# A two-layer decoder step: the recurrence stage rebuilt around 64x64 tiles, merged copies and a different split of the engines' work

## The chip, the cores and the metric

The kernel runs on one core of one Trainium2 chip. The metric is the device time of one execution in microseconds (us). A core has five engines with instruction streams of their own: TensorE (in the profile PE, its weight loads PEld), VectorE (DVE), ScalarE (ACT), GpSimd (POOL) and SyncE (SP), which here issues most of the transfers. They meet only at semaphores. A shorter time is better.

## The reference

One inference step of a trunk of two layers, for a prompt of 2048 tokens and eight samples of four tokens. Each layer normalizes, projects to 4224 columns, runs an RWKV-7 recurrence (8 heads of 64) on one part of the columns and differential attention on another, multiplies each by a SiLU gate, and projects back.

```python
def rwkv7_scan(S0, r, decay, k, v, a_vec, b_vec):
    def step(S, inp):
        r_t, w_t, k_t, v_t, a_t, b_t = inp
        sa = jnp.einsum('bhvk,bhk->bhv', S, a_t)
        S = S * w_t[:, :, None, :] + sa[..., None] * b_t[:, :, None, :] + v_t[..., None] * k_t[:, :, None, :]
        return S, jnp.einsum('bhvk,bhk->bhv', S, r_t)
...
def rwkv7_branch(...):
    xs = c + (shifted - c) * shift_mu
    r, k, v, xw, xa = jnp.split(xs, [W, 2 * W, 3 * W, 3 * W + DECAY_RANK], axis=-1)
    w = -jax.nn.softplus(-(decay_w0 + jnp.tanh(xw) @ decay_lora_b)) - 0.5
    decay = jnp.exp(-jnp.exp(w))
    a = jax.nn.sigmoid(iclr_a0 + xa @ iclr_lora_b)
    kk = heads(k * key_k)
    kk = kk / jnp.maximum(jnp.sqrt(jnp.sum(kk * kk, axis=-1, keepdims=True)), 1e-12)
    k = k * (1.0 + (a - 1.0) * key_a)
    y, S = rwkv7_scan(S0, r_h, d_h, k_h, v_h, -kk, kk * a_h)
    y = (y - mean) * rsqrt(var + GN_EPS) * lnx_w + lnx_b
    y = y + sum(r_h * k_h * bonus_r_k) * v_h
    return y * jax.nn.silu(gate), S
...
for l in range(DEPTH):   # layer: norm, projection, rwkv7_branch | attention, gates, projection, residual
```

The change is to how the kernel computes `rwkv7_branch` for the prompt. Projections, attention and the sample tokens are computed by the same code before and after.

## The kernel before

Each layer is four stages, one after the other, with all engines meeting at the end of each: the input projection, the recurrence, the attention, the output projection. Only the recurrence and a few instructions at its two ends are touched. The projection stage already does the recurrence's preparation of the first columns beside its own work.

**Units and slots.** The recurrence does not step token by token. It takes the 2048 tokens in 16 units of 128 (two chunks of 64 for each of 8 heads), and for each unit solves the triangular system that the 64 steps of a chunk form, by doubling: X grows through five levels (`LEVELS`, v = 0 to 4), each level being a product Y = N X (`y_made`, L749), a mask on VectorE that moves it to SBUF (L567), and two products of Y with X and with its transpose (`x_made`, L760 and L763), which ScalarE copies back to SBUF, X in L412 and the transpose XT in L414. Level v+1 can only start when level v has been copied back. To have something to do meanwhile, every engine works on several units in one slot, in an order written out by hand in its loop `for s in SLOTS`: in slot s the levels of unit s; for unit s-1 the products that give the new state and the output (`w_made` L782, `gq_made` L789, `z_local` L796 and L798, `z_made` L813, `out_state` L824, `out_tokens` L834); for unit s+1 the score matrices and the transposes (`scores` L769, `turned` L776, the first X L922 and L924); for unit s-2 the normalization of the output; for unit s-3 the mix with the gate; and for half unit s+3 the preparation: token shift, the two small projections for decay and rate (L716), the key's norm (L720, L725) and the bonus (L729). A full slot is one in which all of these units exist.

**Where the products run.** A 64x64 matmul uses one quarter of TensorE's 128x128 array: the half of the rows that its operands' partitions say and the half of the columns that its output's partitions say. `units` lists the 16 products of one step: four head columns c, two row halves h and j. In L749 and L760 the row half and the column half go through all four combinations. In L763 and L834 the column half is the same as the row half, so that two of the four quarters are used.

**Engines.** VectorE does the masks, the scores' masks (L572), the token shift (L497), the decay scan (L509), the elementwise products of the preparation (L512, L518, L520 among them), the state's update (L617) and the normalization with the gate (L584 to L611). L584 is the sum over the 64 values of each head, the first instruction of VectorE's slot, and serves here as the mark at which slots start. GpSimd does two instructions of eight columns in a slot (L701, L702). ScalarE copies products out of PSUM and does the exponentials and tanh. In the projection stage GpSimd splits weights (L2128 to L2131) and VectorE squares inputs (L2158).

## Time and profile before

| | us |
|---|---|
| Median of 3 executions | 4424.16 (4422.69 to 4432.13) |
| Profiled execution, whole | 4432.03 |
| Its span, first to last instruction | 4429.8 |
| Layer 0: projection, to | 801 |
| Layer 0: recurrence | 801 to 1325 (524; TensorE 463.90, VectorE 368.11, ScalarE 317.09, GpSimd 29.33 busy) |
| Layer 0: attention and output projection | 1325 to 2200 |
| Layer 1: projection, with the turn between the layers | 2200 to 3026 |
| Layer 1: recurrence | 3026 to 3526 (500; TensorE 435.97, VectorE 350.84, ScalarE 301.97, GpSimd 29.32 busy) |
| Layer 1: attention and output projection | 3526 to 4429.8 |

Over the whole span TensorE is busy 3996.1 us (90%), VectorE 2064.3 (47%), ScalarE 1592.3 (36%), GpSimd 600.7 (14%). A busy time is the sum of the instructions' durations on that engine; since matmuls overlap one another, a row of the timeline for a run of matmuls tells more by when the next row starts than by its own length. Stage limits are read to the microsecond from the timeline, where the engines meet.

### The profile page before, as it was taken

How to read it: one execution, taken by the hardware profiler on the slowest of the kernel's cores; microseconds unless marked ns; L12 is line 12 of the kernel's file. 1: busy time of each engine (PE TensorE's matmuls, PEld its weight loads, DVE VectorE, ACT ScalarE, POOL GpSimd, SP SyncE). 2: the span in 40 equal slices, each digit the busy share in tenths (PEclk: the TensorE clock that was granted, in tenths of full speed). 3: DMA queues.
4: the chain of work that ended last, by engine and by line, in shares of the span. 5: the costliest groups of instructions: out<-in, count | busy, mean ns of one | idle time of the engine just before them, and what ended most of it. 6: DMA issues, size and time to landing. Idle time of an engine off the chain costs nothing.

```text
span 4429.8 us, 113443 instructions
## 1 busy us (share of the span) xinstructions
PE 3996.1 (90%) x49138; PEld 3487.3 (79%) x49138; DVE 2064.3 (47%) x4531; ACT 1592.3 (36%) x3379; POOL 600.7 (14%) x346
## 2 busy tenths in 40 slices
PE   7999999899978888879989999998999698988798
PEld 7999999788865565558989999997888565655588
DVE  6111112677745555554241111136777455565465
ACT  3000001466645665552110000015666465665421
POOL 5222221000000000012032222210000000000111
PEclk9999999899989999988999999998999899999899
DMA  3111112111114354344221111221111242543532
GB/s 141 67 69 73 72 73 79 45 49 48 41 53 143 125 177 134 100 141 148 110 73 73 72 73 72 76 73 40 52 46 35 83 158 87 176 139 110 168 135 78
DMA packets 227844, 410.46 MB, mean 93 GB/s; under 512 B 32786, under 2 KB 136980, under 8 KB 214292
## 3 DMA queue, kind: packets, MB, share of 16 engines
q1 hardware_dynamic: 213236, 320.15, 22.4%
q10 hardware_dynamic: 14112, 83.07, 4.6%
q8 instruction: 388, 6.36, 0.6%
q14 instruction: 108, 0.88, 0.1%
HBM read 296.39 MB, written 106.76 MB: 91 GB/s over the span
## 4 chain that ended last, share of the span: by engine, by line
PE 68%; DVE 13%; ACT 7%; issue 4%; PEld 3%; DMA 2%; SPq 2%; POOL 1%; ACTq 0%; DVEq 0%; PEldq 0%; POOLq 0%
PE psum L2248 11%; PE psum L2251 11%; PE psum L2250 11%; PE psum L1416 5%; PE psum L1444 4%; PE psum L763 2%; PE psum L1432 2%; ACT arena L1228 2%; PE psum L1188 2%; PE psum L1750 2%; PE psum L1751 2%; PE psum L1752 2%; PE psum L834 1%; DVE arena L567 1%; PE psum L1180 1%
## 5 line engine op out<-in xcount | busy, mean ns | idle before, releaser
L2248 PE MATMUL psum<-x_hi,w_parts 128*128 128x416 f32 x2640 | 933.4, 354 | 42.6 <-POOL w_parts L2131 17.1
L2251 PE MATMUL psum<-x_hi,w_parts 128*128 128x416 f32 x2640 | 935.3, 354 | 0.0
L2250 PE MATMUL psum<-x_lo,w_parts 128*128 128x416 f32 x2624 | 918.5, 350 | 0.0
L2147 DVE TENSOR_TENSOR arena<-psum,arena 128x416 f32<-128x416 f32 x330 | 195.0, 592 | 1195.0 <-PE psum L2251 1190.6
L2248 PEld LDWEIGHTS psum<-x_hi,w_parts 128*128 128x128 f32 x2640 | 498.3, 189 | 52.6 <-POOL w_parts L2131 19.0
L2250 PEld LDWEIGHTS psum<-x_lo,w_parts 128*128 128x128 f32 x2624 | 495.0, 189 | 9.0 <-issue 0.6
L2251 PEld LDWEIGHTS psum<-x_hi,w_parts 128*128 128x128 f32 x2640 | 497.7, 189 | 3.4
L1324 DVE TENSOR_SCALAR_CACHE_REDUCE arena<-psum 128x512 f32<-128x512 f32 (+3 forms) x640 | 357.7, 607 | 298.5 <-PE psum L1416 159.6
L375 ACT ACTIVATE arena<-arena 128x256 f32<-128x256 f32 x16 | 8.0, 502 | 1328.2 <-POOL arena L2135 1328.2
L1444 PE MATMUL psum<-arena 128*128 128x128 f32 x2176 | 311.8, 285 | 64.1 <-ACT arena L1237 46.8
L1416 PE MATMUL psum<-arena 64*128 64x512 f32 (+3 forms) x1280 | 323.4, 609 | 41.3 <-DVE arena L1324 22.9
L1444 PEld LDWEIGHTS psum<-arena 128*128 128x128 f32 x2176 | 279.3, 199 | 78.3 <-issue 51.4
L1228 ACT ACTIVATE arena<-arena 128x128 f32<-128x128 f32 (+15 forms) x256 | 309.5, 1209 | 8.2 <-DVE arena L1330 8.2
L2128 POOL TENSOR_TENSOR w_parts<-arena 128x1024 fp32r<-128x1024 f32 (+1 forms) x68 | 130.7, 1922 | 1154.3 <-PE psum L2251 956.5
L1750 PE MATMUL psum<-m_hi,wo_parts 128*128 128x416 f32 x640 | 236.4, 369 | 34.8 <-DVE m_lo L1698 34.8
L1237 ACT ACTIVATE arena<-psum 128x512 f32<-128x512 f32 (+3 forms) x320 | 170.3, 532 | 249.8 <-PE psum L1432 249.8
L1432 PEld LDWEIGHTS psum<-ident,arena 128*128 128x128 f32 x1088 | 123.5, 146 | 160.1 <-DVE arena L1337 64.5
L1432 PE MATMUL psum<-ident,arena 128*128 128x128 f32 x1088 | 189.3, 292 | 64.6 <-DVE arena L1337 40.5
L1751 PE MATMUL psum<-m_lo,wo_parts 128*128 128x416 f32 x640 | 230.8, 361 | 0.0
L1752 PE MATMUL psum<-m_hi,wo_parts 128*128 128x416 f32 x640 | 229.8, 359 | 0.0
L1104 ACT ACTIVATE arena<-psum 128x512 f32<-128x512 f32 x256 | 155.3, 607 | 198.7 <-PE psum L1188 198.7
L1416 PEld LDWEIGHTS psum<-arena 64*128 64x128 f32 x1280 | 112.0, 199 | 144.2 <-issue 108.3
(341 smaller groups left out, 6485.8 us busy)
## 6 DMA issues: line engine op xcount, KB each, us to landing
arena<-in_cache_k SPq DMA_DIRECT2D x256, 256.0 KB, 2.8
arena<-in_cache_v SPq DMA_DIRECT2D x256, 256.0 KB, 3.0
out_proj_t<-arena ACTq DMA_DIRECT2D x60, 1040.5 KB, 4.1
arena<-in_w_in SPq DMA_DIRECT2D x66, 512.0 KB, 3.4
arena<-out_proj_t SPq DMA_DIRECT2D x96, 257.0 KB, 3.3
arena<-out_proj_t SPq DMA_DIRECT2D x24, 1024.0 KB, 6.1
x_res<-in_x SPq DMA_DIRECT2D x10, 1664.0 KB, 12.7
m_raw<-mixed_t SPq DMA_DIRECT2D x8, 1664.0 KB, 10.8
```

The costliest lines, as they stand in the source:

```text
L1228: e = act.activation(src, src, ACT.Exp, bias=nm[:, t % 2, a:a + 1], accum_out=l12[:, par(t), i, a:a + 1])
L1324: x_ = dve.tensor_scalar(dst, bank[2 * (J % 2) + a][:, 0:w], 0.125, NEG, ALU.mult, ALU.max, accum_out=mxp[:, t % 2, a, j:j + 1])
L1416: mm = pe.matmul(bank[2 * (J % 2) + a][:, 0:w], kq[h % 2][hs(a), 0, i * P:(i + 1) * P], kq[h % 2][hs(a), 1, j * GRP:j * GRP + w], start=Tr ...
L1432: mm = pe.transpose(bank[4][:, c * P:(c + 1) * P], S0[:, t % 3, k * P:(k + 1) * P], ident[:, :])
L1444: mm = pe.matmul(bank[5][:, 0:P], PT_[:, G % 4, c, :], vtok[:, k, :], start=(k == 0), stop=(k == i))
L1750: pe.matmul(bank[q % 3][:, 0:TG], wh, mh, start=(k == 0), stop=False)
L1751: pe.matmul(bank[q % 3][:, 0:TG], wh, ml, start=False, stop=False)
L1752: mm = pe.matmul(bank[q % 3][:, 0:TG], wl, mh, start=False, stop=(k == KT - 1))
L2147: dve.tensor_tensor(ost[:, b % 2, 1 + g * TG:1 + (g + 1) * TG], bank[PB[q % 7]][:, 0:TG], RSTD[:, cols(g)], ALU.mult).then_inc(p_ev, 1)
L2248: pe.matmul(bank[PB[q % n]][:, 0:TG], w_hi[:, b % 3, k, :], x_hi[:, g, k, :], start=(k == 0), stop=False)
L2250: pe.matmul(bank[PB[q % n]][:, 0:TG], w_hi[:, b % 3, k, :], xl, start=False, stop=False)
L2251: mm = pe.matmul(bank[PB[q % n]][:, 0:TG], w_lo[:, b % 3, k, :], x_hi[:, g, k, :], start=False, stop=(k == KT - 1))
```

## The change

Both layers' recurrence is rewritten; what it computes is the same. The main pieces, with the names of the code after:

- X and its transpose lie in one buffer `XX`; the last product of a level is written next to the first in PSUM banks 0 and 1, and one copy of 1024 columns (L435 after) takes both. `wu_out` and `gq_out` are merged in the same way. The next level's first product waits for the whole copy.
- Products whose row half equalled the column half are written so that all four quarters occur: `x_made`'s second product, `out_tokens` (with `out_state`), `w_made`, `out_turned`.
- The two small projections, which stood in two places of the slot with a ScalarE step between them, are issued in one place, their four matmuls alternating between row halves and going to two banks.
- The transposes of a unit (`turned`: 8 transposes of 128x128 each time) become `turned_av` and `turned_bk`, with half-height transposes and, for the half that has to change sides, 64x64 products with a unit matrix.
- GpSimd takes six operations on two 128x512 tensors per slot that VectorE did (the six products below, the bonus an addition): kf, K and R of the preparation, the gate, the bonus and the mix; the gate's addition is an instruction of its own there. The mean is folded into the centring.
- The order on every engine is new. `w_made` stands at the end of the unit's own slot, not in the next one. On SyncE the store of the mixed output comes first in the slot, then the gate, the raw columns and the small projections' columns.

```diff
         AMV, VT, KK = cv(2, 8, P), cv(3, 8, CH), cv(3, 8, CH)
-        X, XT, Yp = cv(2, 8, CH), cv(2, 8, CH), cv(8, CH)
+        XX, Yp = cv(2, 2, 2, 4, CH), cv(8, CH)
         WU, GQ = cv(8, P), cv(2, 4, P)
-        mix, yc, ysb = cv(2, 4, P), cv(4, P), cv(4, P)
...
+        def rwkv_scalar(act):
+
+            def x_out(u, v):
+                xT.wait(act, u, v + 1)
+                if v < NL - 1:
+                    xA.inc(act.activation(XX[:, u % 2].rearrange("p s x c k -> p (s x c k)"), both(0), ACT.Copy))
+                else:
+                    xA.inc(act.activation(XX[:, u % 2, :, 0], pair(0, 0), ACT.Copy))
+
+            def wu_out(t):
+                wT.wait(act, t)
+                wA.inc(act.activation(WU.rearrange("p u k -> p (u k)"), both(4), ACT.Copy))
+
+            def gq_out(t):
+                gT.wait(act, t)
+                gA.inc(act.activation(GQ.rearrange("p j c k -> p (j c k)"), both(4), ACT.Copy))
+
...
+        def key_blend(eng, m):
+            blend_a.wait(eng, m)
+            xk_v.wait(eng, m)
+            kf_g.inc(eng.tensor_tensor(prep_of(m).kf[:, :, :], prep_of(m).tw[:, :, :], prep_of(m).xk[:, :, :], ALU.mult))
...
+        def rates_r(eng, m):
+            exp_a.wait(eng, m)
+            xr_v.wait(eng, m)
+            r_g.inc(eng.tensor_tensor(q4(RA[m // 2 % 3][:, m % 2 * 2:m % 2 * 2 + 2, 0, :]), q4(prep_of(m).xr), E[:, :, :, 1:CH + 1], ALU.mult))
+
+        def rates_k(eng, m):
+            expi_a.wait(eng, m)
+            kf_g.wait(eng, m)
+            k_g.inc(eng.tensor_tensor(Kf[m // 2 % 2][:, m % 2 * 2:m % 2 * 2 + 2, :], prep_of(m).kf[:, :, :], prep_of(m).Ei[:, :, :], ALU.mult))
...
+                smB.wait(dve, n)
+                ntD.inc(dve.tensor_tensor(BS[:, n % 3, :, 2, :], BS[:, n % 3, :, 2, :], eye2[:, :].unsqueeze(1).to_broadcast([P, 8, CH]), ALU.add))
+
+            def x_first(n):
+                ntD.wait(dve, n)
+                for h in range(2):
+                    for j in range(2):
+                        i_ = dve.tensor_tensor(XX[hs(h), n % 2, h ^ j, 0], BS[hs(j), n % 3, 4 * h:4 * h + 4, 2, :], mX1[hs(j), :].unsqueeze(1).to_broadcast([CH, 4, CH]), ALU.mult)
+                x0D.inc(i_)
...
-                fW.inc(dve.scalar_tensor_tensor(mix[:, r % 2, :, :], sg[:, :, :], 0.5, ysb[:, :, :], ALU.mult, ALU.mult))
-                fW.close()
+            def centred(q):
+                yAll.wait(dve, q)
+                sum_v.inc(dve.tensor_reduce(st(0), ypair, AX.X, ALU.add))
+                sum_v.wait(dve, q)
+                yc_v.inc(dve.scalar_tensor_tensor(ych, wide(st(0)), -1.0 / CH, ypair, ALU.mult, ALU.add))
```

```diff
         def rwkv_gpsimd(pool):
+
+            def mix_out(r):
+                sg_g.wait(pool, r)
+                y2_g.wait(pool, r)
+                stored.wait(pool, r - 2)
+                mix_g.inc(pool.tensor_tensor(mix[:, r % 2, :, :], sg[:, :, :], ysb[:, :, :], ALU.mult))
+
+            def root(q):
+                var_v.wait(pool, q)
+                eps_g.inc(pool.tensor_scalar(fst[:, 2, :], fst[:, 1, :], GN_EPS, 1.0, ALU.add, ALU.mult))
+                eps_g.wait(pool, q)
+                pow_g.inc(pool.tensor_tensor(fst[:, 3, :], fst[:, 2, :], mhalf[:, 0:8], ALU.pow))
+
+            def gated(q):
+                tg_a.wait(pool, q)
+                sg1_g.inc(pool.tensor_scalar(sg[:, :, :], sg[:, :, :], 1.0, 0.5, ALU.add, ALU.mult))
+                sg1_g.wait(pool, q)
+                sg_g.inc(pool.tensor_tensor(sg[:, :, :], sg[:, :, :], gate[:, :, :], ALU.mult))
+
+            def bonus_added(r):
+                ys_a.wait(pool, r)
+                bv_v.wait(pool, odd(r))
+                y2_g.inc(pool.tensor_tensor(ysb[:, :, :], ysb[:, :, :], bv[r // 2 % 4][:, :, r % 2 * P:r % 2 * P + P], ALU.add))
+
             for s in SLOTS:
-                u, t, n, q, r, m, lt = roles(s)
-                if q is not None:
-                    fV.wait(pool, q, F_VAR)
-                    fP.link(pool, q, pool.tensor_scalar(fst[:, 2, :], fst[:, 1, :], GN_EPS, 1.0, ALU.add, ALU.mult))
-                    fP.inc(pool.tensor_tensor(fst[:, 3, :], fst[:, 2, :], mhalf[:, 0:8], ALU.pow))
-                    fP.close()
-
-        def prep_tensor(pe, m, k):
+                if unit(s - 3):
+                    mix_out(s - 3)
+                if unit(s - 2):
...
+        def loras_made(pe, m):
+            lin_a.wait(pe, m // 2)
+            bv_v.wait(pe, m - 1)
+            for c in range(2):
+                for a in range(2):
+                    mm = pe.matmul(b2(2 + a)[:, c, :], lwp[hs(a), m % 2 * 2 + c, :], lin[hs(a), :], start=True, stop=True)
+                    if c:
+                        (zw_t, za_t)[a].inc(mm)
```

```diff
+            turn = lambda v, h, j: h ^ j if v % 2 else h
 
             def y_made(u, v):
                 if v == 0:
-                    ntD.wait(pe, u, 1)
-                    x0A.wait(pe, u, 1)
-                    mvA.wait(pe, u, 1)
+                    x0A.wait(pe, u)
                 else:
                     xA.wait(pe, u, v)
                 for c, h, j in units:
-                    mm = pe.matmul(b8(h)[at(h, j), c, :], BS[hs(j), u % 3, ix(c, h), 2, :], X[hs(j), u % 2, ix(c, h), :], start=True, stop=True)
+                    mm = pe.matmul(b8(j)[hs(turn(v, h, j)), c, :], BS[hs(j), u % 3, 4 * h + c, 2, :], XX[hs(j), u % 2, turn(v - 1, h, j), 1, c, :], start=True, stop=True)
                 yT.inc(mm)
 
             def x_made(u, v):
                 yV.wait(pe, u, v + 1)
-                if v:
-                    xtA.wait(pe, u, v)
-                else:
-                    x0D.wait(pe, u, 1)
                 if v < NL - 1:
                     for c, h, j in units:
-                        mm = pe.matmul(b8(h)[hs(j), 4 + c, :], XT[at(h, j), u % 2, ix(c, h), :], Yp[at(h, j), ix(c, h), :], start=True, stop=True)
-                    xT.inc(mm)
+                        a = turn(v, h, j)
+                        pe.matmul(b8(a)[hs(j), 4 + c, :], XX[hs(a), u % 2, turn(v - 1, h, j), 0, c, :], Yp[hs(a), 4 * j + c, :], start=True, stop=True)
                 for c, h, j in units:
-                    mm = pe.matmul(b8(2)[at(h, j), ix(c, h), :], Yp[at(h, j), ix(c, h), :], XT[at(h, j), u % 2, ix(c, h), :], start=True, stop=True)
-                xtT.inc(mm)
+                    a = turn(v, h, j)
+                    mm = pe.matmul(b8(a)[hs(turn(v + 1, h, j)), c, :], Yp[hs(a), 4 * j + c, :], XX[hs(a), u % 2, turn(v - 1, h, j), 0, c, :], start=True, stop=True)
+                xT.inc(mm)
...
+                scores(n, Kf, scK)
+
+            def turned_av(n):
+                smK.wait(pe, n)
+                for c in range(4):
+                    pe.transpose(b8(6)[:, c, :], RA[n // 2 % 3][hs(0), c, 1, n % 2 * P:n % 2 * P + P], ident[hs(0), hs(0)])
+                    for j in range(2):
+                        pe.matmul(b8(7)[hs(1 - j), c, :], RA[n // 2 % 3][hs(1), c, 1, toks(n, j)], ident[hs(1), hs(1)], start=True, stop=True)
+                for c in range(4):
+                    for h in range(2):
+                        mm = pe.transpose(b8(6 + h)[:, 4 + c, :], Vf[n // 2 % 2][hs(h), c, n % 2 * P:n % 2 * P + P], ident[hs(h), hs(h)])
+                avT.inc(mm)
+
+            def turned_bk(n):
+                avA.wait(pe, n)
+                for k, src in enumerate((Bf, Kf)):
                     for c in range(4):
-                        mm = pe.transpose(b4(g)[:, c, :], src[:, c, n % 2 * P:n % 2 * P + P], ident[:, :])
-                made.inc(mm)
-                made.close()
+                        for h in range(2):
+                            mm = pe.transpose(b8(6 + h)[:, 4 * k + c, :], src[n // 2 % 2][hs(h), c, n % 2 * P:n % 2 * P + P], ident[hs(h), hs(h)])
+                bkT.inc(mm)
...
             def w_made(t):
+                xA.wait(pe, t)
+                ys_a.wait(pe, t - 2)
                 for c, h, j in units:
-                    mm = pe.matmul(b4(4 + h)[hs(j), c, :], XT[at(h, j), t % 2, ix(c, h), :], AMV[at(h, j), t % 2, ix(c, h), :], start=True, stop=True)
+                    a = across(h, j)
+                    mm = pe.matmul(b4(4 + h)[hs(j), c, :], XX[hs(a), t % 2, h, 0, c, :], AMV[hs(a), t % 2, 4 * h + c, :], start=True, stop=True)
                 wT.inc(mm)
...
             def out_tokens(t):
-                ySt.wait(pe, t, 1)
-                ySt.close()
+                ySt.wait(pe, t)
                 for k in range(2):
                     for c, h, j in units:
-                        i = ix(c, h)
+                        i = 4 * h + c
                         lhs, rhs = (BS[hs(j), t % 3, i, 1, :], WU[hs(j), i, CH:P]) if k else (SK[hs(j), t % 3, i, 0, :], VT[hs(j), t % 3, i, :])
-                        mm = pe.matmul(b8(6 + h)[hs(j), c, :], lhs, rhs, start=False, stop=(k == 1), skip_group_check=True)
+                        mm = pe.matmul(b8(6 + h)[hs(across(h, j)), c, :], lhs, rhs, start=False, stop=(k == 1), skip_group_check=True)
                 yAll.inc(mm)
-                yAll.close()
 
             def out_turned(q):
-                fV.wait(pe, q, F_YN)
-                if q:
-                    fA.wait(pe, q - 1, FA_YS)
-                for c in range(4):
-                    mm = pe.transpose(b4(4)[:, c, :], yc[:, c, :], ident[:, :])
-                fT.inc(mm)
-                fT.close()
+                yn_v.wait(pe, q)
+                if unit(q + 1):
+                    zV.wait(pe, q + 1)
+                else:
+                    ys_a.wait(pe, q - 1)
+                for c, h, j in units:
+                    a = across(h, j)
+                    mm = pe.matmul(b8(4 + j)[hs(h), c, :], yc[hs(a), 4 * h + c, :], ident[hs(a), hs(a)], start=True, stop=True)
+                yt_t.inc(mm)
...
+                if unit(s + 1):
+                    x_first(s + 1)
+                if main(s + 3):
+                    bonus_made(pe, s + 3)
+                if unit(s):
+                    w_made(s)
```

The order of the instructions, first on TensorE in a full slot of layer 0, from the products of the new state to the next level. Before, in that stretch (L776 is `turned`, L760 and L763 `x_made`, L813 `z_made`, L720 the key's sums, L749 `y_made`):

```order
L796 MATMUL psum<-arena 64x64 x16
L798 MATMUL psum<-arena 64x64 x16
L776 MATMUL psum<-ident,arena 128x128 x8
L760 MATMUL psum<-arena 64x64 x16
L763 MATMUL psum<-arena 64x64 x16
L813 MATMUL psum<-arena,ident 64x64 x8
L813 MATMUL psum<-arena 64x64 x8
L720 MATMUL psum<-arena 128x2 x4
L749 MATMUL psum<-arena 64x64 x16
```

After, the same stretch (L831 is `y_made`, L910 and L912 `z_local`, L839 and L842 `x_made`, L925 `z_made`, L867 and L869 the first of four pairs of `turned_av`):

```order
L831 MATMUL psum<-arena 64x64 x16
L910 MATMUL psum<-arena 64x64 x16
L912 MATMUL psum<-arena 64x64 x16
L839 MATMUL psum<-arena 64x64 x16
L842 MATMUL psum<-arena 64x64 x16
L925 MATMUL psum<-arena,ident 64x64 x8
L925 MATMUL psum<-arena 64x64 x8
L867 MATMUL psum<-ident,arena 128x64
L869 MATMUL psum<-ident,arena 64x64 x2
```

The transposes stood between `z_local` and the level's products; now they stand behind the first state product, and alternate between an operation on one row half with 128 columns out and two on 64.

GpSimd, at the end of the projection and the first slot with a normalization. Before, in every slot two instructions (L701, L702), with the projection's last rows ahead of them:

```order
L2129 TENSOR_TENSOR arena<-arena 128x1024
L2131 TENSOR_TENSOR w_parts<-arena,w_parts 128x1024
L2135 MEMSET arena 128x8
L701 TENSOR_SCALAR arena<-arena 128x8
L702 TENSOR_TENSOR arena<-arena,mhalf 128x8
```

After, a full slot (L728 `mix_out`, L732 and L734 the root, L738 and L740 the gate, L543 kf, L560 K, L745 the bonus, L555 R):

```order
L732 TENSOR_SCALAR arena<-arena 128x8
L734 TENSOR_TENSOR arena<-arena,mhalf 128x8
L738 TENSOR_SCALAR arena<-arena 128x512
L740 TENSOR_TENSOR arena<-arena 128x512
L543 TENSOR_TENSOR arena<-arena 128x512
L560 TENSOR_TENSOR arena<-arena 128x512
L745 TENSOR_TENSOR arena<-arena 128x512
L555 TENSOR_TENSOR arena<-arena 128x2x256
L728 TENSOR_TENSOR arena<-arena 128x512
```

Six operations on two 128x512 tensors (five products and the bonus's addition) and one with scalars stand where nothing stood; each waits at its semaphore in this order.

## Rows read from the trace of the kernel before

**Rows 1.** Windows: us, busy PE, PEld, DVE, ACT, POOL, clock, DMA, GB/s.

```profile
801.00:877.20 76.20, 68.58 (x1749) 58.74 (x1749) 54.45 (x106) 45.83 (x101) 0.00 (x0) 0.84 0.14 41
877.20:1217.60 340.40, 315.34 (x10139) 280.41 (x10133) 264.63 (x511) 226.48 (x493) 20.17 (x22) 0.99 0.16 45
1217.60:1298.30 80.70, 67.29 (x2507) 62.12 (x2502) 36.66 (x66) 37.41 (x73) 5.50 (x6) 0.98 0.20 58
1298.30:1325.00 26.70, 12.69 (x294) 10.63 (x286) 12.37 (x21) 7.37 (x16) 3.66 (x4) 0.71 0.11 31
```

**Rows 2.** The timeline of VectorE, L584: start us, us, engine, line, operation.

```profile
877.22 0.68 DVE L584 TENSOR_REDUCE arena<-psum 128x8 f32<-128x512 f32 x1
...
1217.57 0.68 DVE L584 TENSOR_REDUCE arena<-psum 128x8 f32<-128x512 f32 x1
```

**Rows 3.** The waits of TensorE, 877 to 1218 us: total us, times, longest.

```profile
PE psum L763 <- DVE arena L567: 10.5, 10, 1.4
PE psum L760 <- DVE arena L567: 3.9, 13, 0.4
PE psum L725 <- DVE arena L526: 3.7, 9, 0.4
PE psum L749 <- ACT arena L487: 3.0, 12, 0.2
```

**Rows 4.** The timeline of TensorE inside one slot, 1012 to 1016 us.

```profile
1012.64 0.65 PE L798 MATMUL psum<-arena 64*64 64x64 f32 x32
1013.22 1.09 PE L776 MATMUL psum<-ident,arena 128*128 128x128 f32 x8
1014.68 0.69 PE L760 MATMUL psum<-arena 64*64 64x64 f32 x32 [0.37 <-DVE arena L567]
1015.20 1.10 PE L763 MATMUL psum<-arena 64*64 64x64 f32 x32
1016.13 0.57 PE L813 MATMUL psum<-arena,ident 64*64 64x64 f32 x14
```

**Rows 5.** The same timeline, L716 and L834 with the row that follows each.

```profile
1005.78 1.13 PE L716 MATMUL psum<-arena 64*128 64x256 f32 x4
1006.84 0.69 PE L749 MATMUL psum<-arena 64*64 64x64 f32 x32
...
1027.98 2.02 PE L834 MATMUL psum<-arena 64*64 64x64 f32 x62
1029.79 0.27 PE L922 MATMUL psum<-ident,arena 64*64 64x64 f32 x2
```

**Rows 6.** The same timeline in the attention stage, L1416 and the row after.

```profile
1648.19 1.13 PE L1416 MATMUL psum<-arena 64*128 64x512 f32 x4
1649.25 0.66 PE L1432 MATMUL psum<-ident,arena 128*128 128x128 f32 x4
```

**Rows 7.** The lines view of VectorE, 877 to 1218 us: busy us, mean ns.

```profile
L512 DVE TENSOR_TENSOR arena<-arena 128x512 f32<-128x512 f32 x11 | 7.6, 691 | 4.8 <-ACT arena L406 4.8
...
L518 DVE TENSOR_TENSOR arena<-arena 128x512 f32<-128x512 f32 x11 | 7.0, 639 | 0.0
```

**Rows 8.** The lines view by form of ScalarE, whole span, line 1237.

```profile
L1237 ACT ACTIVATE arena<-psum 128x512 f32<-128x512 f32 x224 | 133.4, 596 | 231.5 <-PE psum L1432 231.5
...
L1237 ACT ACTIVATE arena<-psum 128x256 f32<-128x256 f32 x32 | 12.2, 383 | 6.1 <-PE psum L1432 6.1
```

**Rows 9.** The timeline of GpSimd in the first projection.

```profile
5.64 1.04 POOL L2129 TENSOR_TENSOR arena<-arena 128x512 f32<-128x512 f32 x1
...
18.20 3.55 POOL L2129 TENSOR_TENSOR arena<-arena 128x1024 f32<-128x1024 f32 x1
```

**Rows 10.** The timeline of VectorE in the first projection, L2158.

```profile
20.03 2.61 DVE L2158 TENSOR_TENSOR sq_even<-sq_even 128x832 f32<-128x832 f32 x1
...
48.40 1.02 DVE L2158 TENSOR_TENSOR sq_odd<-sq_odd 128x832 f32<-128x832 f32 x1
```

942 lines of the change are left out of this document (455 added, 487 removed).

## The prediction

> **What bounds the kernel now.** I read the stages first, then the recurrence slot by slot, then what TensorE waits for in it. The change touches only the recurrence, twice. In layer 0 the stage falls into a start, eleven full slots, three slots without preparation, and a tail [rows 1]. VectorE's L584 opens slot 2 at 877.22 and slot 13 at 1217.57, so eleven full slots take 340.35 us, 30.94 each [rows 2]. In them TensorE is busy 315.34 of 340.40 us at a granted clock of 0.99, VectorE 264.63, ScalarE 226.48 and GpSimd 20.17 [rows 1]. TensorE therefore sets the slot, less what it waits: four waits, 10.5 + 3.9 + 3.7 + 3.0 = 21.1 us, come from VectorE's masks (L567), its reciprocal (L526) and a late copy (L487) [rows 3]: 1.92 us a slot. So two things can make a slot shorter: less time on TensorE's products, and these waits. The reader is to see in the timeline that products on four quarters and on two differ: L760's 32 records (16 products) take 0.52 us to the next row's start, L763's, on two, 0.93 [rows 4].
>
> **TensorE's products, per full slot.** (a) L763, five levels: 1015.20 to 1016.13 is 0.93; on four quarters as L760, 1014.68 to 1015.20, 0.52 [rows 4]. -0.41 x 5 = -2.05. (b) L834 has 32 products on two quarters, 1027.98 to 1029.79, 1.81 [rows 5]; at 2 x 0.52, -0.77. (c) The small projections: L716 takes 1005.78 to 1006.84, 1.06, for two 256-column products on one row half [rows 5], twice a slot. Alternating between row halves they should take the time of one: in attention, four records of 512 columns on 64 rows also take 1.06 [rows 6]. -1.06. (d) The transposes, L776: eight in 1.09 [rows 4], twice. `turned_bk` has 16 half-height ones; between a slot's 64x64 step of 16 (0.52) and no gain (1.09) I take 0.65, -0.44. `turned_av` alternates four times between one operation with 128 columns out and two with 64. The trace has no such alternation. If the shapes overlap as equal ones do, it saves 0.2; if at each of the eight changes the overlap with the next is lost (L760's row lasts 0.69 and the next begins after 0.52, so 0.17 [rows 4]), it costs 8 x 0.17 - 0.2 = +1.2. I take +0.5, the middle, since no row is nearer to one end. (e) `out_turned`, 16 small products (0.52) for four of L776's kind (half of 1.09): nothing. Sum: -2.05 - 0.77 - 1.06 - 0.44 + 0.5 = -3.82.
>
> For (d) the Trainium skill, page "TensorEngine Tiling (Array Packing)", section "Key Properties", says that changing the tiling mode, and not only the tile, drains TensorE. By that rule `turned_av` would stand at +1.2 and the slot 0.7 us above my sum; no row of before shows the change of mode often enough to settle it.
>
> **The waits.** The 1.92 us stand behind VectorE's order and load. Six operations of 0.64 to 0.69 us leave VectorE [rows 7], 4.1 us of its 24.06 per slot (264.63 / 11), and its masks are placed earlier in the new order, so I let all four go. Three new ones come. First, the merged copy: a ScalarE copy of 512 columns takes 596 ns and one of 256 383 [rows 8], so 1024 take about 596 + 2 x 213 = 1022. The next level's Y waits for all of it, not for the first 0.60; five times 0.43 is 2.1 at most, none if other products fill the time. In each level one or two other steps of 0.5 to 1.1 us stand between, so I take 0.3. Second, GpSimd: 512 elements took 1.04 there against 0.68 on VectorE [rows 7, 9], so six take 6.2 of a slot, and with the scalar addition and what it does now about 9: not a bound. But beside GpSimd VectorE's 832 elements took 2.61 where alone 1.02 [rows 10], and GpSimd's 1024 took 3.55 where two of 1.04 would do [rows 9]: both wait for each other. If half of VectorE's work reads two SBUF operands, some 40% of the 6.2 us meets it, 2.5 us of stretch; between none and all of it reaching TensorE I take a fifth, 0.5, as VectorE now idles a fifth of the slot. Third, R is now the last of GpSimd's slot, behind the bonus, which waits for ScalarE's scaled output; every second slot the scores of the next begin with R. Behind that wait on TensorE stand `x_made` and the small projections, so VectorE and ScalarE too. I count it inside the 0.5, and up to 1 us more in the range. Net: -1.92 + 0.3 + 0.5 = -1.12.
>
> SyncE's new order puts the mix's store ahead of three loads; the store waits for GpSimd's mix, early in its slot, and the loads feed work one to three slots later, so I cost it at nothing. If that cover failed, the token shift would come late and VectorE idle in its place. `w_made` only changes place. The four partial first-X products on VectorE are one instruction more than before, shorter than L518's 0.64 [rows 7]; I count half of that, 0.3, in its load and nothing on the path.
>
> **The sum.** A full slot: 30.94 - 3.82 - 1.12 = 26.0, 4.9 less. Eleven: 53.9. The start of 76.2 us [rows 1] holds two slots with the five levels but only part of the rest, 4 each: 8. Slots 13 to 15, 80.7 us [rows 1], have (a), (b), (d) and (e), no small projections: 2.5 each, 7.5. The tail, 26.7 us [rows 1], waits on single chains: 1. Together 70.4, and the second layer runs the same loop: 141. The profiled execution took 4432.03, so it would take 4291. It lies 7.9 above the median of the three, 4424.16; the same 141 off the median gives 4283, which I forecast. Each microsecond of a full slot is worth 70.4 / 4.9 x 2 = 28.7 us. A slot of 25.3 to 27.3 gives 4263 to 4320, the forecast's own range.
>
> **The rivals.** *More than that.* Shape changes cost nothing (-0.2 instead of +0.5) and the collisions stay off TensorE's path (0.5 not paid): slot 24.8, saving 6.1, 175 us, 4249; with the copy hidden too, 24.5, 4240. For it: GpSimd's products fall where VectorE has other work with one operand in PSUM. Against it: nothing in this trace shows such shape changes free.
>
> *VectorE becomes the bound.* Each GpSimd operation holds VectorE for its whole length; from the point where that is more than VectorE's idle time, VectorE sets the slot. VectorE would be busy 24.06 - 4.1 + 0.3 = 20.3, plus 6.2 = 26.5; it idles 30.94 - 24.06 = 6.9 us per slot, partly for TensorE, and with TensorE 3.8 faster 3.1 remain: 29.6. Saving 1.3, 37 us, 4387. For it: 2.61 against 1.02 [rows 10]. Against it: only a part of VectorE's instructions meets one of GpSimd's.
>
> The Trainium skill, page "SBUF — State Buffer", section "Who interferes with whom", states this as a rule: a VectorE instruction with two SBUF inputs contends with a GpSimd instruction that reads SBUF, and whoever issues first has the shared port for its whole instruction. The 2.61 and 3.55 agree with it; by it VectorE's masks and score masks, with one operand in PSUM, are free of the lock.
>
> *Slower: TensorE is bound by the number of its instructions, not by the array.* The new slot has more of them: 16 half transposes for 8, 16 small products for 4, two of 64 for one of 128, so 976 records for 920. If what TensorE takes in is the limit, the mean of before, 10139 records in 340.4 us [rows 1], 29.8 per us, is the ceiling, and 976 take 32.8 us: 1.8 more than 30.94. Eleven slots and the rest in proportion, 26 us a layer, 52 in all: 4476. For it: that mean is held over eleven slots, in which TensorE waits 1.92 us of 30.94. Against it: L760's 32 records in 0.52 us [rows 4] are 62 per us, so the ceiling is not there within a step. It decides from the point where no stretch as long as a slot exceeds 31.5 records per us (976 / 30.94).
>
> *No change*: a chain through ScalarE takes the place of TensorE, the slot staying at 30.9. ScalarE has 226.48 / 11 = 20.6 of work in a slot, and merging removes a few fixed parts, so this needs waits that add up to the 4.9 exactly; only a small chance.
>
> **How the numbers follow.** Forecast 0.58, more than that 0.14, VectorE bound 0.13, slower by instruction count 0.10, no change 0.05. The first three are faster: 0.85. Slower 0.10, same 0.05; 0.2% or 9 us is about what a measurement of this kernel tells from no change. The range holds the first three cases, with 4240 lowered by 30, one microsecond a slot, since the start runs at a clock of 0.84 [rows 1] and may gain more; its upper end is 4395, a quarter of a microsecond a slot above the second rival: 4210 to 4395.
>
> **What would show it.** After, the second product of `x_made` should take 0.52 to its next row, `out_tokens` 1.0, the small projections 1.1 in one group; VectorE's masks should no longer stand as releaser of TensorE's longest waits. (d) is right if `turned_av` takes 1.3 to 1.9. Wrong if it takes over 2. If VectorE's elementwise lines with two SBUF operands rise from 0.68 to over 1 us, and TensorE waits for L567's successor over 1 us a slot, the second rival is true. If the waits on TensorE name GpSimd's R ahead of the scores, the third new wait is larger than counted. Slots between 30.9 and 33 with no wait and no longer steps would show the instruction count. The forecast is wrong if a full slot is above 27.3 or below 25.3.

## The result: a sixth of the forecast, because TensorE's instructions did not come fast enough

The changed kernel takes 4400.6 us (median of 6 executions, 4391.5 to 4407.0), the kernel before 4422.3 on the same chip (6 executions): a ratio of 0.9952, interval 0.9936 to 0.9968. It is faster, by about 22 us and not by 141, and lies above the forecast's range. Its profiled execution took 4400.49 us (span 4398.7), 31.5 less than that of before; layer 0 gave 12.5 of them, up to the attention's first product (1331.00 before, 1318.46 after). By the same product of layer 1 (3523.56 and 3499.45) 24.1 are gained; the other 7 lie behind it, in stages that the change leaves alone.

The same windows as in [rows 1], now between the changed kernel's marks, the first sum of the output in each slot (L644 after, L584 before; [rows 2]); columns as there:

```profile
801.00:868.65 67.65, 58.77 (x1750) 49.17 (x1751) 51.01 (x95) 39.57 (x78) 12.35 (x9) 0.86 0.16 44
868.65:1195.65 327.00, 286.33 (x10698) 251.20 (x10697) 253.37 (x447) 209.09 (x404) 106.07 (x96) 0.97 0.17 47
1195.65:1282.85 87.20, 62.21 (x2720) 54.69 (x2724) 36.13 (x59) 34.93 (x55) 21.91 (x21) 0.99 0.17 51
```

| layer 0 | before | after | gain | forecast |
|---|---|---|---|---|
| start, to the first mark | 76.2 | 67.65 | 8.6 | 8 |
| eleven full slots | 340.35 | 327.00 | 13.4 | 53.9 |
| three slots without preparation | 80.7 | 87.20 | -6.5 | 7.5 |
| from there to the attention's first product | 32.7 | 35.6 | -2.9 | 1 |

A full slot went from 30.94 to 327.00 / 11 = 29.73 us, where 26.0 was forecast. TensorE is busy 286.33 of 327.00 us, 41 us idle, where before it was 25 of 340. What it waits for has changed entirely. TensorE's waits in these slots (total us, times, longest), for comparison with [rows 3]:

```profile
PE psum L842 <- issue: 12.1, 9, 1.8
PE psum L944 <- issue: 7.5, 4, 2.1
PE psum L889 <- issue: 5.8, 4, 1.6
PE psum L887 <- issue: 4.2, 3, 2.1
...
PE psum L842 <- DVE arena L618: 0.8, 3, 0.3
```

The masks (L618 after, L567 before) held TensorE 14.4 us before and 1.3 now (0.8, and 0.5 in a row of L839). In their place stand waits on "issue": TensorE waits for nothing that the profile shows. All such rows of this view add up to 37.3 us in 33 waits, 3.4 a slot. They fall in the middle of a step: a run of equal products stops for up to 2.1 us and goes on, with no semaphore between. In the kernel before, the same view had four such rows, 3.0 us in all. Two of them, from the stretch of [rows 3]:

```profile
PE psum L813 <- issue: 1.9, 2, 1.2
PE psum L763 <- issue: 0.7, 1, 0.7
```

Where they fall is seen by counting. TensorE's timeline after, from one such gap to the next (the number behind x is the records):

```profile
1001.76 0.64 PE L912 MATMUL psum<-arena 64*64 64x64 f32 x29 [0.57 <-issue]
1002.22 0.22 PE L839 MATMUL psum<-arena 64*64 64x64 f32 x1
1002.23 0.23 PE L912 MATMUL psum<-arena 64*64 64x64 f32 x3
1002.28 0.58 PE L839 MATMUL psum<-arena 64*64 64x64 f32 x28
1002.69 0.22 PE L842 MATMUL psum<-arena 64*64 64x64 f32 x1
1002.69 0.23 PE L839 MATMUL psum<-arena 64*64 64x64 f32 x3
1002.75 0.58 PE L842 MATMUL psum<-arena 64*64 64x64 f32 x28
1003.15 0.22 PE L925 MATMUL psum<-arena,ident 64*64 64x64 f32 x1
1003.16 0.23 PE L842 MATMUL psum<-arena 64*64 64x64 f32 x3
1003.21 0.58 PE L925 MATMUL psum<-arena,ident 64*64 64x64 f32 x14
1003.62 0.22 PE L925 MATMUL psum<-arena 64*64 64x64 f32 x1
1003.64 0.22 PE L925 MATMUL psum<-arena,ident 64*64 64x64 f32 x1
1003.68 0.64 PE L925 MATMUL psum<-arena 64*64 64x64 f32 x15
1005.66 0.27 PE L867 MATMUL psum<-ident,arena 64*128 64x64 f32 x1 [1.34 <-issue]
```

From L912 up to the row ahead of L867 there are 29 + 1 + 3 + 28 + 1 + 3 + 28 + 1 + 3 + 14 + 1 + 1 + 15 = 128 records. Each is a pair of a weight load and a product, so 256 instructions. The page's list of DMA queues has one for instructions, q8; before and after:

```profile
q8 instruction: 388, 6.36, 0.6%
...
q8 instruction: 402, 6.59, 0.6%
```

402 packets with 6.59 MB are 16.4 KB each, and 16.4 KB over 256 instructions are 64 bytes. The counts fit TensorE's records: the changed kernel has 50930 in its whole execution, 397.9 times 128, the kernel before 49138, 383.9 times; each has 4 packets more than that. So a gap stands where one packet of instructions, a block from here on, has been used up and the next has not come.

The trace also has the time of every packet on q8, and it shows this directly. The block that begins at 1001.76 is followed by a packet from 1002.88 to 1004.35; the gap ahead of L867 ends 1.31 us after that, at 1005.66; the next packet starts 1.14 us later, at 1006.80. In the eleven slots 29 "issue" waits are longer than 0.3 us. Every one of them ends 1.25 to 1.61 us after the end of a packet, and the next packet starts 1.04 to 1.70 us after the wait has ended. So a packet is fetched only when the block before it has begun.

### The profile page after: what moved, and what is told of

Read it like the earlier page. It is cut to its first block and busy times, and to the rows that moved or that the text cites. A ratio compares the mean times of both kernels' runs of the same rounds, so it can differ in the third digit from the quotient of the medians.

```text
span 4398.7 us, 117089 instructions
## 1 busy us (share of the span) xinstructions
PE 3913.2 (89%) x50930; PEld 3402.2 (77%) x50930; DVE 2026.8 (46%) x4351; ACT 1542.2 (35%) x3123; POOL 846.6 (19%) x558
## 3 DMA queue, kind: packets, MB, share of 16 engines
q8 instruction: 402, 6.59, 0.6%
## 5 line engine op out<-in xcount | busy, mean ns | idle before, releaser
L2334 PE MATMUL psum<-x_hi,w_parts 128*128 128x416 f32 x2640 | 933.4, 354 | 41.3 <-POOL w_parts L2214 17.1
```

Source lines behind the costliest of these rows:

```text
L2334: pe.matmul(bank[PB[q % n]][:, 0:TG], w_hi[:, b % 3, k, :], x_hi[:, g, k, :], start=(k == 0), stop=False)
```

## The experiments

Theory F, formed from these gaps: TensorE's instructions are fetched in blocks of 128 pairs, and a fetch takes 3.4 to 4 us whatever the block holds; where the array would do a block faster, it waits. Rival A: the array and the known waits set the slot, and the gaps come from something else. Rivals from the prediction: GpSimd holds VectorE. All experiments are edits of the changed kernel. Ratios are to the kernel before, measured beside each on the same chip.

**A run with nothing to wait for** (e1_feed_run).

```diff
+            if l == 0:
+                for i in range(400):
+                    for j in range(2):
+                        for h in range(2):
+                            pe.matmul(b8(j)[hs(h), i % 8, :], ident[hs(j), hs(j)], ident[hs(j), hs(j)], start=True, stop=True)
+                for i in range(200):
...
+                            pe.matmul(b4(j)[hs(h), i % 4, :], ident[hs(j), hs(j)], ident[hs(j), :], start=True, stop=True)
             for s in SLOTS:
```

> The changed kernel, with two runs of products ahead of layer 0's recurrence, while TensorE waits for nothing: 1600 products of 64x64 on 64 columns over all four quarters (3200 records), then 800 on 128 columns (1600 records). Their results are not used. Theory F (feed): TensorE's instructions arrive in blocks of 128 pairs of load and product, about 3.3 to 4 us apart, so that no stretch longer than what is stored ahead can exceed 32 to 38 records per us. Then the first run starts at about 62 records per us (32 in 0.52 us), falls after some hundred records to 32 to 38, with gaps that wait for nothing, one every 128 records, and takes 75 to 95 us; the second needs only 30 per us and has no gaps, about 52 us. Rival A (array): the gaps in the changed kernel have another cause and the array sets the time; the first run keeps 62 records per us and takes 52 us, as does the second.

TensorE's timeline of it: the start of the first run (L962), some twenty rows like its last two left out, and the second (L966):

```profile
798.37 5.17 PE L962 MATMUL psum<-ident 64*64 64x64 f32 x253 [3.82 <-SPq L108]
804.51 2.09 PE L962 MATMUL psum<-ident 64*64 64x64 f32 x128 [0.98 <-issue]
808.24 2.09 PE L962 MATMUL psum<-ident 64*64 64x64 f32 x128 [1.64 <-issue]
...
888.00 7.29 PE L966 MATMUL psum<-ident 64*64 64x128 f32 x250
...
903.31 24.83 PE L966 MATMUL psum<-ident 64*64 64x128 f32 x896 [0.29 <-issue]
```

And the first run's start and what follows its first gap, in the windows view (us, busy PE, PEld, DVE, ACT, POOL, clock, DMA, GB/s):

```profile
798.37:801.10 2.73, 2.73 (x102) 2.73 (x105) 1.24 (x2) 2.50 (x6) 0.00 (x0) 0.50 0.17 48
804.51:887.83 83.32, 48.10 (x2945) 45.02 (x2944) 0.00 (x0) 0.00 (x0) 0.00 (x0) 1.00 0.02 5
```

253 recorded pairs, about two blocks of 128, go without a gap in 5.17 us; in the first 2.73 us of them the granted clock is 0.50, so that they are 48.9 per us and not the 62 that was expected. From then on each 128 take 2.09 us and are followed by a gap of 1.36 to 1.93: a period of 3.45 to 4.0. The run takes 89.5 us in all, and in the second row 2945 records in 83.32 us are 35.3 per us, at the full clock and with the DMA engines at 2%. The second run, 1600 records with twice the columns, hardly gaps (0.29 us): its blocks need 3.5 to 3.7 us by themselves (24.83 / 896 x 128, 7.29 / 250 x 128). It took 46 us instead of the expected 52. So the ceiling is there without the recurrence and its waits, and only one block is held ahead of the one that runs. The period adds up from the packets' times: in this run the next packet starts 1.12 us after a block's first product, lasts 0.99, and 1.38 us after its end the next block begins (medians of 24 gaps), 3.5 together.

**Part of the change undone: more array time, fewer instructions** (e2_two_quarters).

```diff
-   mm = pe.matmul(b8(6 + h)[hs(across(h, j)), c, :], lhs, rhs, ...)          # out_tokens, and out_state alike
+   mm = pe.matmul(b8(6 + h)[hs(j), c, :], lhs, rhs, ...)
...
-   for c, h, j in units:                                                     # out_turned
-       a = across(h, j)
-       mm = pe.matmul(b8(4 + j)[hs(h), c, :], yc[hs(a), 4 * h + c, :], ident[hs(a), hs(a)], start=True, stop=True)
+   for c in range(4):
+       mm = pe.transpose(b4(4)[:, c, :], yc.rearrange("p (c h) v -> p c (h v)", h=2)[:, c, :], ident[:, :])
```

> The changed kernel with one part undone: the output's products (out_tokens) run on two quarters again and out_turned is four 128x128 transposes instead of sixteen 64x64 products; the mean is an instruction of its own again. TensorE's array has 0.8 us more work in a slot (1.81 for 1.0), its instruction stream 28 records less of 976. Theory F (feed): the slot is records over 32.8 per us (976 in 29.73 us), so it falls by 0.85 to 28.9 us and the whole by about 25 us against the changed kernel's 4400. Rival A (array): the slot grows by 0.8 us and the whole by about 23 us.

Eleven full slots:

```profile
872.40:1189.77 317.37, 293.15 (x10404) 257.33 (x10407) 253.84 (x457) 209.95 (x405) 104.70 (x96) 0.98 0.17 48
```

317.37 / 11 = 28.85 us a slot, 0.88 less; the whole 4366.3, ratio 0.9885 [0.9865, 0.9905]. TensorE's busy time is 7 us more than in the changed kernel and the time 10 us less. Rival A has the wrong sign. `out_tokens` on four quarters together with `out_turned` as sixteen products, as placed here, cost more than they gave; the 28 records less all come from `out_turned`, and the edit doesn't try the two apart.

**The same instructions, less array time** (e3_av_grouped).

```diff
                 for c in range(4):
-                    pe.transpose(b8(6)[:, c, :], RA[...][hs(0), c, 1, ...], ident[hs(0), hs(0)])
                     for j in range(2):
                         pe.matmul(b8(7)[hs(1 - j), c, :], RA[...][hs(1), c, 1, toks(n, j)], ident[hs(1), hs(1)], start=True, stop=True)
                 for c in range(4):
+                    pe.transpose(b8(6)[:, c, :], RA[...][hs(0), c, 1, ...], ident[hs(0), hs(0)])
+                for c in range(4):
```

> The changed kernel with turned_av in another order: its eight 64x64 products first and then the twelve half-height transposes, so that the shape changes once and not eight times; the number of instructions is the same. In the changed kernel it takes 2.25 us where nothing stops it. Theory F (feed): turned_av falls to 1.2 to 1.5 us, but the slot stays within 0.2 us of 29.73 and the whole within 6 us, as gaps take what is gained. Rival A (array): the slot falls by about 0.9 us and the whole by 25 us or more.

turned_av's first product and the step that follows it, on the timeline, and the full slots:

```profile
1027.11 0.27 PE L868 MATMUL psum<-ident,arena 64*64 64x64 f32 x1
...
1028.42 0.46 PE L831 MATMUL psum<-arena 64*64 64x64 f32 x15
```

```profile
867.79:1184.86 317.07, 272.85 (x10698) 242.92 (x10697) 253.86 (x447) 209.56 (x404) 107.57 (x96) 0.99 0.17 49
```

turned_av falls from 2.25 to 1.31 us as both expected. But the slot falls too, to 28.82, as rival A said; the ratio is 0.9896 [0.9879, 0.9914]. Theory F in its first form, a mere count, failed here. The mended form, made after this result and with e1: a slow block cannot lend its time to a fast one, since only one block is held ahead, so each block takes the longer of its own array time and its fetch. turned_av has 44 records that took 2.25 us, far over their share of a block; by the mended form its block was bound by the array and gained, while the fast blocks of 64x64 products did not. The rows allow it: TensorE is busy 13.5 us less in the eleven slots and the time falls by 9.9, while the waits on "issue" rise from 37.3 to 43.0. This was theory B in the next experiments.

**Instructions that use no array** (e4_after_more).

> The changed kernel with 54 empty instructions more per slot on TensorE, two behind each step; they use no array. Theory F (feed): 54 instructions are 27 pairs, at 32.8 pairs per us 0.8 us a slot, so 30.5 us and about 25 us more on the whole. Rival A (array): an empty instruction costs only its place in the sequencer, and the slot stays within 0.2 us of 29.73, the whole within 6 us.

This one told nothing of what it was made for: the empty instructions were dropped when the program was built, q8 has 402 packets as without them. It is a second measurement of the changed kernel, on the chip of e1 to e3: 4387.0 us, 0.9943 [0.9926, 0.9961], 327.07 us for the eleven slots. e2 and e3 lie 21 and 18 us under it.

**Fewer instructions and less array time** (e5_z_fold): z_made's product of a unit matrix with the state goes, VectorE adds the unit matrix to G.

```diff
+   giV.inc(dve.tensor_tensor(GQ[:, :, :, 0:CH]..., GQ[:, :, :, 0:CH]..., eye2..., ALU.add))
...
-   for k in range(2):
-       for c in range(4):
-           for h in range(2):
-               mm = pe.matmul(b8(4 + j)[hs(h), c, :], GQ[hs(h), j, c, 0:CH] if k else ident[hs(h), hs(h)], Z[...], ...)
+   for c in range(4):
+       for h in range(2):
+           mm = pe.matmul(b8(4 + j)[hs(h), c, :], GQ[hs(h), j, c, 0:CH], Z[...], ...)
```

> The changed kernel, with z_made's products of a unit matrix with the state (32 records a slot) left out; VectorE adds the unit matrix to G instead, one instruction more of 128x512. 944 records for 976, and TensorE's array has 0.95 us less. Theory B (blocks): TensorE's instructions come in blocks of 128 pairs, only one block ahead, and each block takes the longer of its own products and one fetch of 3.4 to 4 us; the slot falls about in proportion to the records, 29.73 x 944/976 = 28.8, at most to 28.5, and the whole by about 27 us against the changed kernel (ratio to the kernel before 0.988). Rival A (array alone): 28.8 too. If VectorE or GpSimd set the slot, it stays at 29.7 or grows by 0.7.

```profile
865.27:1181.73 316.46, 277.05 (x10336) 241.08 (x10326) 259.64 (x457) 209.11 (x404) 106.58 (x96) 0.97 0.17 48
```

28.77 a slot, ratio 0.9871 [0.9849, 0.9893]. Both theories expected 28.8, so this doesn't tell them apart. It shows that VectorE's additional instruction (6 us more busy) did not take the gain away.

**GpSimd's six operations back on VectorE** (e6_gp_back): `key_blend`, `rates_k`, `rates_r`, `gated`, `bonus_added` and `mix_out` are called in VectorE's loop instead.

> The changed kernel with the six operations on two 128x512 tensors, and the gate's addition, given back to VectorE; GpSimd keeps the two instructions of eight columns. TensorE's stream is untouched. Theory B (blocks): VectorE has about 4.5 us more of 29.7, still under the slot, and the slot stays within 0.5 us of 29.73, the whole within 15 us of the changed kernel. Rival G (GpSimd holds VectorE, and this holds TensorE): the slot falls by 0.5 us or more. Rival V (what was gained came from VectorE's relief): the slot goes back to 30.9 or above, ratio 1.0 or more.

```profile
871.63:1202.77 331.14, 285.88 (x10753) 250.75 (x10755) 265.97 (x521) 211.06 (x405) 20.18 (x22) 0.97 0.16 46
```

30.10 a slot, the whole 0.9951 [0.9933, 0.9970], the same as the changed kernel. So neither did the move bring the gain, nor did the two engines' holding each other take it. VectorE's busy time is only 12.6 us more for the eleven slots, though it does 74 instructions more: beside GpSimd its others had been longer (below).

**All together, and the version that keeps four quarters** (e7_all, e8_all_four). e7 is e2 + e3 + e5, and the first X is turned by eight half-height transposes instead of sixteen products:

```diff
-   for c, h, j in units:
-       pe.matmul(b8(across(h, j))[hs(j), 4 + c, :], XX[hs(h), n % 2, across(h, j), 0, c, :], ident[hs(h), hs(h)], ...)
+   for c in range(4):
+       for h in range(2):
+           pe.transpose(b8(h)[:, 4 + c, :], x0(n)[hs(h), c // 2, c % 2, :, :].rearrange("p j k -> p (j k)"), ident[hs(h), hs(h)])
```

> The changed kernel with four parts rewritten: out_tokens on two quarters with full transposes (28 records less, 0.8 us more array time), turned_av grouped (no record, 0.9 us less), the unit matrix folded into G (32 less, 0.95 us less), and the first X turned by eight half-height transposes instead of sixteen products (24 less, some 0.2 us less). 892 records. Theory B (blocks): 892/128 = 7.0 blocks at 3.75 to 3.9 us, a slot of 26.1 to 27.2, the whole 75 to 105 us under the changed kernel, ratio to the kernel before 0.970 to 0.978; and faster than the version that keeps out_tokens on four quarters (e8). Rival A (array alone): 29.73 + 0.8 - 0.9 - 0.95 - 0.2 = 28.5, and slower than e8 by 0.8 us a slot.

> As e7, but with out_tokens on four quarters and out_turned as sixteen products, as in the changed kernel: 920 records, 0.8 us less array time than e7. Theory B (blocks): 920/128 = 7.2 blocks at 3.75 to 3.9 us, 27.0 to 28.0 a slot, 0.5 to 0.9 us above e7. Rival A (array alone): 27.7, 0.8 us below e7.

The eleven full slots of e7, then of e8:

```profile
868.88:1170.18 301.30, 270.26 (x9814) 236.88 (x9816) 257.59 (x467) 209.82 (x405) 103.55 (x96) 1.00 0.18 51
```

```profile
864.23:1171.20 306.97, 266.03 (x10122) 232.72 (x10120) 259.15 (x457) 208.59 (x403) 105.50 (x96) 0.97 0.17 50
```

e7: 27.39 a slot, 4308.3 us, 0.9756 [0.9734, 0.9777], the fastest version here. Its slot is 0.2 above the expected 26.1 to 27.2. e8: 27.91, 4328.9, 0.9806 [0.9784, 0.9828]. The version with more array time (0.8 us a slot by the expectation, 0.4 by the busy times) and 28 fewer records is faster by 20 us, as theory B said and against rival A. Over these versions, the records recorded in eleven slots by their time:

| kernel | records per us | us a slot |
|---|---|---|
| before | 10134 / 340.35 = 29.8 | 30.94 |
| changed | 10698 / 327.00 = 32.7 | 29.73 |
| e2_two_quarters | 10404 / 317.37 = 32.8 | 28.85 |
| e3_av_grouped | 10698 / 317.07 = 33.7 | 28.82 |
| e5_z_fold | 10336 / 316.46 = 32.7 | 28.77 |
| e6_gp_back | 10753 / 331.14 = 32.5 | 30.10 |
| e8_all_four | 10122 / 306.97 = 33.0 | 27.91 |
| e7_all | 9814 / 301.30 = 32.6 | 27.39 |

Slots from 27.4 to 30.1 us, and 32.5 to 33.7 records per us in all; before, with waits of its own, it stayed under that.

One more thing differs between these versions, the granted clock. In the eleven slots of layer 0, and then of layer 1, it stood at 0.50 for 17.1 and 13.7 us in the changed kernel, 10.2 and 13.7 in e2, none and 13.7 in e7, 20.5 and 27.3 in e8. Half the clock costs at most half of such a time. So the clock may be 3.4 us of the 18.7 that e2 gains on the changed kernel in both layers' slots, where rival A expected 17.6 more. But it may be as much as the 16.8 by which e7 leads e8 there: that rival A's lead for e8 did not come is shown, how much of e7's lead is the feed's is not.

**GpSimd again, with the feed relieved** (e9_all_gp_back: e7 with e6's edit).

> The version with 892 records (e7_all), with the six operations and the gate's addition given back from GpSimd to VectorE. In the changed kernel that move was worth nothing that could be measured. Theory B2 (VectorE had slack only because the feed of TensorE's instructions held the slot at 29.7): with slots of 27.2 VectorE's load, about 25 to 26 us of instructions and waits in order, now tells, and this version is 0.5 to 2 us a slot slower than e7, 15 to 60 us on the whole, ratio 0.980 to 0.990. Rival N (the move never mattered): within 6 us of e7, ratio 0.975 to 0.977.

4331.2 us, 0.9807 [0.9785, 0.9828], 23 us over e7: 0.3 a slot in layer 0 (304.68 for e7's 301.30) and 2.1 in layer 1 (by the marks 29.0 for 26.9). So the move to GpSimd is worth something once TensorE's instructions hold the slot less; for the changed kernel itself e6 shows no gain on the whole. e9 and e7 were measured on different chips, and the 23 us are also the difference of their ratios.

**The last slot** (e10_loads_later). In the changed kernel the last slot's output products stop for 5 us; TensorE's timeline:

```profile
1275.88 0.68 PE L944 MATMUL psum<-arena 64*64 64x64 f32 x30
1281.59 1.23 PE L944 MATMUL psum<-arena 64*64 64x64 f32 x34 [5.03 <-issue]
```

The packet that it waits for starts 7.23 us after the one before it, at 1279.18. In that time the attention's first loads run, with the DMA engines busy to 0.98 (windows view, columns as above):

```profile
1276.00:1282.00 6.00, 0.97 (x54) 0.83 (x49) 0.00 (x0) 1.99 (x5) 2.18 (x2) 0.88 0.98 331
```

```diff
-                if s == NU - 1:
+                if s == NU:
                     attn_ahead(sp, l)
```

> The changed kernel, with the attention's first loads (two of 1 MB) issued one slot later, behind the last unit's levels. In the changed kernel the last slot has a gap of 5.0 us in layer 0 and 3.7 in layer 1 in the middle of out_tokens that waits for nothing, while the loads run. Theory D (the loads delay the fetch of TensorE's instructions): both gaps fall under 2 us and the stage ends 3 to 6 us sooner in each layer, if the attention does not wait for the later loads. Rival C (the gap is the usual one of a block): the gaps stay at 3 us or more, and the time stays within 4 us of the changed kernel's or grows, as the attention starts later.

The gap is gone: no "issue" wait over 1.6 us stands in the last three slots of either layer, and in layer 0 no two packets start more than 4.5 us apart there. The last three slots of layer 0:

```profile
1209.23:1288.74 79.51, 61.06 (x2712) 53.81 (x2713) 35.93 (x59) 34.69 (x54) 19.84 (x20) 1.00 0.09 24
```

The last three take 79.51 instead of 87.20; in layer 1, where the gap had been 3.65, the marks give 80.3 instead of 81.6. From slot 13 to the attention's first product the stage is 12.0 us shorter than in the changed kernel's profile in layer 0 and 4.1 in layer 1; against e4, the same program profiled again, 5.8 and 2.2. Expected were 3 to 6. So large loads delay the fetch of instructions. Without the gap the three slots are 1.2 us under the 80.7 of before, though, and not 7.5: the gap is not all that went wrong there. The whole is 0.9907 [0.9874, 0.9940], its interval just overlapping the changed kernel's; this profiled execution had slower full slots (30.25, at a mean clock of 0.94), ahead of the place of the edit, so its sum is no measure of the edit.

## Why the prediction was wrong

What bounds the kernel: right for before, TensorE with four waits on VectorE and ScalarE. The steps one by one, on the timeline after, each with the row that follows:

```profile
1015.56 1.11 PE L944 MATMUL psum<-arena 64*64 64x64 f32 x64
1016.55 0.29 PE L887 MATMUL psum<-ident,arena 64*64 64x64 f32 x2
...
1024.24 1.14 PE L779 MATMUL psum<-arena 64*128 64x256 f32 x8
1025.46 0.70 PE L831 MATMUL psum<-arena 64*64 64x64 f32 x31
...
1027.00 0.69 PE L839 MATMUL psum<-arena 64*64 64x64 f32 x32
1027.52 0.65 PE L842 MATMUL psum<-arena 64*64 64x64 f32 x32
1027.98 0.83 PE L904 MATMUL psum<-arena 64*64 64x128 f32 x20
...
1034.87 0.27 PE L867 MATMUL psum<-ident,arena 64*128 64x64 f32 x1
...
1037.12 0.69 PE L831 MATMUL psum<-arena 64*64 64x64 f32 x32
```

- (a) x_made's second product takes 1027.52 to 1027.98, 0.46 (forecast 0.52): right. (b) out_tokens takes 0.99 (1.04): right. (c) the two small projections 1.22 (1.06, and no second group): right but for 0.16. (d) turned_bk takes 0.64 (0.65), 979.91 to 980.55: right. turned_av takes 2.25, from 1034.87 to 1037.12, where 1.09 + 0.5 was forecast: 0.66 too little, near the upper bound of +1.2, and over the 2 that the prediction named as the sign that (d) is wrong. The Trainium skill, page "TensorEngine Tiling (Array Packing)", section "Key Properties", had said that a change of mode drains TensorE. The trace agrees: in e3, with seven changes fewer, turned_av is 0.94 us shorter, 0.13 each. I took the middle between the two.
- The waits: the masks' went as forecast, 14.4 to 1.3 us; TensorE does not wait for R ahead of the scores in any row. The merged copy holds TensorE in no row of the full slots; it does in the slots without preparation (below).
- By these the slot would be 26.0 + 0.66 + 0.16 = 26.8. It was 29.73. The step that failed is the sum itself, that a slot is TensorE's products and its waits on other engines: a third term, the supply of instructions, has no place in it. 3.4 us a slot of "issue" waits stand in the trace, where the kernel before had 0.3.
- The rival "slower" named the number of TensorE's instructions as the bound and was given 0.10. It was priced wrong and dismissed for a wrong reason. Its ceiling was the mean of the kernel before, 29.8 records per us, which nothing showed to be a limit; e1 has 35.3 at best. So its price was not +1.8 us a slot but a floor, 976 / 35.3 = 27.6, above the 26.8 of products and waits. The 2.1 us from there to 29.73 are not worked out from anything but the slot itself (976 / 32.7 = 29.8); theory B puts them down to blocks that take longer in the array than a fetch, such as turned_av's, and to the longer packets of a stage with other transfers (1.08 us in the middle of the list, up to 1.9). The rival's own sign, slots of 30.9 to 33, did not come either. And the argument against it, 32 records in 0.52 us [rows 4], looked at a stretch shorter than what TensorE holds, two blocks. To refute a ceiling of supply the stretch has to be longer than the store.
- The sign was in the trace of before and I left it out: the four "issue" rows, 3.0 us, two of them shown above, in a stage of 30 records per us, in the middle of steps.
- VectorE as the bound: refuted by e6, though the mutual hold is there and was sized well. Lines of VectorE that meet GpSimd's, after (busy us, mean ns):

```profile
L580 DVE SCALAR_TENSOR_TENSOR arena<-arena 128x256 f32<-128x256 f32 x22 | 21.8, 1028 | 0.0
...
L591 DVE SCALAR_TENSOR_TENSOR arena<-arena 128x512 f32<-128x512 f32 x11 | 11.1, 1005 | 0.0
```

 In e6, without GpSimd beside them, the same lines take 480 and 686 ns (478 and 692 before, as L533 and L539). These two add 1.1 + 0.3 us a slot; with L549, L634, L601 and L654 the stretch is 2.6. 2.5 was estimated. VectorE's masks, with one operand in PSUM, are not stretched: L618 takes 691 ns, L567 took 686. As VectorE has room, it reached TensorE with next to nothing, not 0.5.
- Start and tail: the start gave 8.6 (8). The three slots without preparation lost 6.5 instead of gaining 7.5. TensorE is busy 5.1 us less there (62.21 for 67.29) and idle 11.6 more. The waits on "issue" are 15.6 for 8.8, with the gap of e10 among them. The merged copy, which these slots' 7.5 left out, adds 6.3, and the other waits fall by 1.5. Its row of TensorE's waits from 1195.65 to 1282.85:

```profile
PE psum L831 <- ACT arena L435: 6.3, 9, 1.1
```

 That is 2.1 us a slot, just what the prediction gave as the most it could cost when no other products fill the time; the preparation's steps, which stand between the levels in a full slot, are missing here. In e4 the three slots lose 2.7 and not 6.5, so part of the size is chance. The tail grew by 2.9, in e4 by 0.5; whether the bonus and the mix on GpSimd lengthen it stays open.

Together: 53.9 - 13.4 = 40.5 us are missing in the full slots of layer 0. Some 28 of them are idle time. TensorE's was to fall by 1.12 x 11 = 12.3 us and rose by 15.6, from 25.1 to 40.7: the waits on "issue" grew by 34.3 (37.3 for 3.0), and its other idle time fell 6.4 further than forecast, as the 0.8 us a slot of new waits on the copy and on GpSimd did not come. The other 13 are products: TensorE was to be busy 3.82 x 11 = 42.0 us less and is 29.0 less. turned_av and the projections are (0.66 + 0.16) x 11 = 9 of these; for the last 4 the lower clock, 0.97 for 0.99, is a candidate that no run tests.

## What to carry to other kernels

In a stretch of many short instructions, an engine has three limits: its work, its waits, and the rate at which its instructions arrive; count instructions per us over windows of 5 us and more, and look for waits on nothing at equal numbers of instructions. Splitting an operation into smaller ones that use the array better costs instructions, and near that limit the version with fewer, less efficient instructions wins (e2 over the changed kernel). Time saved on another engine was worth nothing that could be measured at that limit (e6), and something once it had been eased (e9).
